# Attention rows written by fp32 transposes in groups of eight

### Which function is being tuned?

```python
def fox_attend(q, k, v, f_q, f_k, q_pos, k_pos):
    s = jnp.einsum('bqhd,bkhd->bhqk', q, k, preferred_element_type=jnp.float32)
    s = s + jnp.swapaxes(f_q, 1, 2)[..., :, None] - jnp.swapaxes(f_k, 1, 2)[..., None, :]
    s = jnp.where(k_pos[None, :] <= q_pos[:, None], s, -1e30)
    p = jax.nn.softmax(s, axis=-1)
    return jnp.einsum('bhqk,bkhd->bqhd', p.astype(v.dtype), v)

# prompt: q, k normed to fp32, f = cumsum(log_sigmoid(h @ w_f + b_f)) over the 1024 tokens
```

### Which lines change?

The columns of `negF` and `QS` now lie behind 64 zeroed columns of a wider tile. A row set is no longer made by a product with the identity that writes PSUM partitions 64 to 65 (or 64 to 67). Instead the last 64 + 2 (or 64 + 4) columns that end with the wanted ones are transposed, so that the wanted rows land on partitions 64 and up and other columns of the tile land on partitions 0 to 63. For the keys the four row transposes of a bank come first, and the four key transposes then overwrite partitions 0 to 63. For the shift only partitions 64 to 67 are read.

```diff
--- before.py
+++ after.py
@@ -160,8 +160,10 @@
         sNat = put("sNat", [NS, 3, 512])
         lf = put("lf", [P, NB + 1, NH])
         lft = put("lft", [P, NB + 1, NH])
-        negF = put("negF", [P, NB, NH, 2], F32R)
-        QS = put("QS", [P, NB, 4], F32R)
+        negF_led = put("negF_led", [P, HD + NB * NH * 2], F32R)
+        negF = negF_led[:, HD:].rearrange("p (b h r) -> p b h r", h=NH, r=2)
+        QS_led = put("QS_led", [P, HD + NB * 4], F32R)
+        QS = QS_led[:, HD:].rearrange("p (b r) -> p b r", r=4)
         prevT = put("prevT", [P, 4, 16])
         uOut = put("uOut", [P, 4, 10])
         rsq = put("rsq", [P, 2, 2 * NB])
@@ -1089,9 +1091,10 @@
                     pe.wait_ge(a_max, n) if c == 0 else pe.wait_ge(a_q2, 2 * g - 1)
                 bank = RING[c]
                 for b in range(4 * c, 4 * c + 4):
-                    o = ps[:, bank, (b % 4) * P:(b % 4 + 1) * P]
-                    turn(o[0:HD, :], QK[:, 1, b, g * HD:(g + 1) * HD])
-                    last = pe.matmul(o[HD:HD + 2, :], negF[:, b, g, :].bitcast(F32), ident[:, :], start=True, stop=True)
+                    at_row = 2 * (NH * b + g)
+                    turn(ps[0:HD + 2, bank, (b % 4) * P:(b % 4 + 1) * P], negF_led[:, at_row:at_row + HD + 2].bitcast(F32))
+                for b in range(4 * c, 4 * c + 4):
+                    last = turn(ps[0:HD, bank, (b % 4) * P:(b % 4 + 1) * P], QK[:, 1, b, g * HD:(g + 1) * HD])
                 last.then_inc(a_tk, 1)
 
             def queries_turned(g, c):
@@ -1130,8 +1133,7 @@
                     pe.wait_ge(a_shift, h + 1)
                 bank = RING[(16 + c) % 3]
                 for b in range(4 * c, 4 * c + 4):
-                    last = pe.matmul(ps[HD:HD + 4, bank, (b % 4) * P:(b % 4 + 1) * P], QS[:, b, :].bitcast(F32), ident[:, :],
-                                     start=True, stop=True)
+                    last = turn(ps[0:HD + 4, bank, (b % 4) * P:(b % 4 + 1) * P], QS_led[:, 4 * b:4 * b + HD + 4].bitcast(F32))
                 last.then_inc(a_again, 1)
 
             def scores_turned(h, p):
@@ -2089,6 +2091,8 @@
                          op1=ALU.subtract))
 
             dve.wait_ge(setup_pe, 2)
+            dve.memset(negF_led[:, 0:HD].bitcast(F32), 0.0)
+            dve.memset(QS_led[:, 0:HD].bitcast(F32), 0.0)
             dve.memset(QS[:, :, 0:2].bitcast(F32), 1.0)
             dve.memset(sc[:, :, PAGES, :], NEG)
             link(dve.memset(peaks[:, :, :], NEG))
```

### What did one profiled run look like?

One profiled execution on the slowest core, in us unless ns is written; L12 is line 12 of the kernel. 1 busy time (PEld: TensorE's weight loads), 2 busy tenths in 40 slices (PEclk: granted clock), 3 DMA queues, 4 the chain that ended last, 5 costly groups with the idle time before them and its releaser, 6 DMA issues.

```text
span 2876.2 us, 42218 instructions
## 1 busy us (share of the span) xinstructions
PE 2768.0 (96%) x16931; PEld 2495.9 (87%) x16931; DVE 1328.4 (46%) x2130; ACT 551.7 (19%) x861; POOL 885.6 (31%) x490
## 2 busy tenths in 40 slices
PE   5999989999999999999998999999999999999998
PEld 3899955557899999999998999944999999999998
DVE  4215767773463434343437114166354443544445
ACT  4200014442231100100113123144140001010100
POOL 2322245553223232323232332200232324333330
PEclk9999989999999999999999999999999999999999
DMA  8311167776313223223112123141311111111111
GB/s 318 120 42 44 47 222 241 243 256 216 103 59 106 71 89 102 67 96 110 37 52 96 45 74 110 30 149 64 111 37 45 52 36 51 36 58 41 47 44 59
DMA packets 208122, 275.34 MB, mean 96 GB/s; under 512 B 10742, under 2 KB 152713, under 8 KB 201068
## 3 DMA queue, kind: packets, MB, share of 16 engines
q1 hardware_dynamic: 204812, 255.89, 27.2%
q10 hardware_dynamic: 3024, 16.88, 1.5%
q0 software_dynamic: 144, 0.52, 0.0%
HBM read 245.24 MB, written 28.04 MB: 95 GB/s over the span
## 4 chain that ended last, share of the span: by engine, by line
PE 90%; DVE 5%; ACT 2%; issue 1%; DMA 1%; SPq 0%; DVEq 0%; ACTq 0%
PE ps L863 69%; PE ps L881 4%; PE ps L849 2%; PE ps L1161 2%; PE ps L1005 1%; PE ps L1186 1%; DVE xT L1873 1%; PE ps L1094 1%; PE ps L1313 1%; PE ps L1121 1%; PE ps L1302 1%; PE ps L1146 1%; PE ps L1341 1%; PE ps L912 1%; PE ps L1320 1%
## 5 line engine op out<-in xcount | busy, mean ns | idle before, releaser
L764 POOL CAST whi<-stage 128x1024 fp32r<-128x1024 f32 x194 | 207.5, 1070 | 1762.6 <-PE ps L863 1297.9
L863 PE MATMUL ps<-hh,whi 128*128 128x344 f32 x2832 | 608.5, 323 | 6.2 <-issue 2.5
L863 PE MATMUL ps<-hl,whi 128*128 128x344 f32 x2832 | 602.2, 321 | 0.0
L863 PE MATMUL ps<-hh,wlo 128*128 128x344 f32 x2832 | 598.4, 320 | 0.0
L765 POOL TENSOR_TENSOR wlo<-stage,whi 128x1024 fp32r<-128x1024 f32 x194 | 519.4, 2677 | 15.5
L863 PEld LDWEIGHTS ps<-hh,whi 128*128 128x128 f32 x2832 | 475.1, 188 | 26.9 <-issue 25.2
L863 PEld LDWEIGHTS ps<-hl,whi 128*128 128x128 f32 x2832 | 480.2, 189 | 0.0
L863 PEld LDWEIGHTS ps<-hh,wlo 128*128 128x128 f32 x2832 | 472.5, 188 | 0.0
L863 PE MATMUL ps<-hid_hi,whi 128*128 128x344 f32 x1536 | 330.8, 323 | 10.7 <-DVE xT L1873 10.7
L1894 DVE TENSOR_TENSOR tmp<-tmp 128x1032 f32<-128x1032 f32 x64 | 81.4, 1271 | 532.3 <-ACT tmp L1504 532.3
L863 PE MATMUL ps<-hid_lo,whi 128*128 128x344 f32 x1536 | 326.2, 320 | 0.0
(11 more groups left out here) (342 smaller groups left out, 2539.6 us busy)
## 6 DMA issues: line engine op xcount, KB each, us to landing
stage<-in_w_ff_dram SPq DMA_DIRECT2D x128, 512.0 KB, 3.9
kpages<-in_cache_k_dram SPq DMA_DIRECT2D x128, 256.0 KB, 3.8
vpages<-in_cache_v_dram SPq DMA_DIRECT2D x128, 256.0 KB, 3.8
ada_late<-in_w_ada_dram SPq DMA_DIRECT2D x32, 1024.0 KB, 5.4
stage<-in_w_in_even_dram SPq DMA_DIRECT2D x25, 512.0 KB, 3.9
stage<-in_w_in_odd_dram SPq DMA_DIRECT2D x25, 512.0 KB, 3.9
xstore<-xT ACTq DMA_DIRECT2D x2, 4128.0 KB, 12.6
xT<-xstore SPq DMA_DIRECT2D x2, 4128.0 KB, 13.3
```

The lines of the kernel that those rows point to most:

```text
L764: link(pool.tensor_copy(whi[:, u.c % 4, :], stage[:, u.c % 2, :]))
L863: last = pe.matmul(ps[:, 3 * t.par + c, 0:CH], w, x[:, c * CH:(c + 1) * CH], start=(k == 0 and q == 0), stop=(k == n - 1 and q == 2))
```

### What were the times without the change?

| what | value |
|---|---|
| time, median of 3 runs | 2874.97 us (2873.2 to 2877.28) |
| span of the profiled execution, first to last instruction | 2876.2 us |
| mean granted clock of the tensor engine | 0.983 |
| TensorE busy (matmul) | 2768.0 us, 96% |
| TensorE busy (weight load) | 2495.9 us, 87% |
| VectorE busy | 1328.4 us, 46% |
| ScalarE busy | 551.7 us, 19% |
| GpSimd busy | 885.6 us, 31% |

### What was predicted before the run?

The tensor engine was taken to set the pace in the head loop. Seven key sets and eight shift sets give 17.5 + 7 = about 25 us, less 3 us given back: 2853 us, range 2845 to 2864 us.

### Did it help?

Change in run time: -0.66%.

The kernel takes 2855.46 us (median of four runs, 2850.81 to 2857.24) against 2874.09 us for the kernel before (four runs). The ratio is 0.9934 with a 95% interval of 0.9922 to 0.9945: 18.6 us, 0.66%, faster. The profiled executions differ by more, 2853.3 against 2876.2 us. About 2 us of that lies ahead of the first key transposes and 2 to 3 us behind the attention, where nothing was changed.

The account below looks back on a forecast made before the run.

Parts of the forecast that it names:

- The claim that the extra columns cost nothing: Key and shift sets: 66- and 68-column transposes run at 0.11 us each; otherwise 0.31 us or more, about 2885 us.
- The saving per key set: Key transposes and rows of a head: 4.3 us becomes 1.8 us, 2.5 us off, 17.5 us over seven sets.
- The saving per shift set: Eight shift products of a head: 1.84 us becomes 0.9 us, 0.9 us off, 7 us over eight sets.
- The amount given back at the start of a head: Head start: VectorE's own work becomes the limit and takes 0.3 to 0.5 us a head off the gain, 3 us in all.
- the first key set is hidden by other work: Key set ahead of the first head: other work hides it, so only seven key sets count towards the gain.
- the faster loading would fit: Cached key pages in the head loop: they must come about a tenth faster than 261 GB/s, which should still fit.

### Why was the prediction right?

The forecast was 2853 us, between 2845 and 2864; the kernel took 2855.46 us, 18.6 us less than before.

The main cause is tensor engine time at the start of each attention head, and it comes in three parts. A steady head, from one shift set to the next and without disturbance, fell from 33.17 to 30.55 us. With the row products merely grouped ahead of the key transposes it took 31.78 us: 1.39 us of the 2.62 was the price of mixing products and transposes one by one. With the key rows as transposes and the shift rows still as products it took 31.08 us: another 0.70 us from the key rows' shorter work (1.20 us off the set, 0.50 of it given back). The shift rows gave the last 0.53 us. With the transposes ungrouped the head stayed at 30.50 to 30.56 us, so the order matters only as long as the rows are products. Whether it is the kind of operation or its writing from partition 64 up that makes the mixture dear, no run separates.

The claim that the extra columns cost nothing held. Wide transposes of 66 and 68 columns start 0.11 us apart, like those of 64, where a product took 0.23 us in a row of its kind and a mixed pair 0.54 us. The Trainium skill, Perfetto Trace Analysis, section Transposes, asks to use the transpose operation for logical transposes in place of a standard matmul; this case agrees, with the two paces just given.

The saving per key set was put at 2.5 us and measured 2.63 us (4.30 to 1.67). The saving per shift set was put at 0.9 us: its work did fall to half (1.84 to 0.92 us by the pace of the transposes), but the next product now waits 0.24 us for ScalarE's copy of the shift, and only 0.53 us came through. That term was mis-sized.

The amount given back at the start of a head was put at 0.3 to 0.5 us, and VectorE was named as the engine that limits it. Both were off. It is mostly ScalarE: the chain of waits runs along its exponential, denominators and copies for about 8 us, and the tensor engine idles 0.56 us before the first scores of the next head's new keys and queries (0.29 before) and loses 0.28 us in the query set. With the second copies on ScalarE cut from 512 to 16 columns, two undisturbed heads took 29.90 and 30.00 us in place of 30.55. With the 0.39 us that the shift lost, a head gave back 0.94 of the 3.55 us of work removed.

The step that failed outright was that the first key set is hidden by other work. VectorE and ScalarE stood waiting for that set, and from the first key transpose to the first shift the time fell from 28.2 to 24.8 us, 3.4 us. The granted clock was low there (0.67 between 380 and 400 us in the kernel before), and the set took 6.7 us (382.92 to 389.60) in place of the 4.30 us in a head: it was dearer, not cheaper.

That error was covered by one in the other direction, so that the total came within 3 us of the forecast partly by luck. All of the steady heads gained, but in the profiled execution head 2 did not (33.18 before, 33.40 after) and head 7 lost 0.9 us. Late in head 1 VectorE fell behind: it waited 0.93 us for GpSimd's product of a key page, then small operations stretched over GpSimd's work, and early in head 2 the tensor engine stood for 0.98 us at the sequence's output products. The windows of that stretch of the kernel after (columns PE, PEld, DVE, ACT, POOL busy, then the granted clock, DMA share, GB/s):

```profile
470.00:472.00 2.00, 1.02 (x8) 0.67 (x7) 1.34 (x4) 1.53 (x4) 1.62 (x1) 1.00 0.79 267
...
474.00:476.00 2.00, 2.00 (x9) 1.66 (x8) 1.41 (x3) 1.48 (x4) 2.00 (x1) 0.50 0.82 300
```

Behind the pause the granted clock fell to the lower of its two levels, 1.2 GHz, and the key set took 2.58 us (472.34 to 474.92) in place of 1.67. So the head with a pause of one microsecond is nearly three longer than a steady one (33.40 against 30.55 us). With the shift rows alone put back to products no head was disturbed, and from the first shift set to the last masking that kernel took no longer (241.5 us) than the kernel after (242.1 us): the disturbances cost about as much as the shift rows had gained. That kernel's total was 10 us longer, and nearly all of that lies in the feed-forward loop (622.9 against 613.0 us). The forecast had allowed for late pages and judged that the faster loading would fit; on average it did (277 against 261 GB/s), but VectorE's reserve at the end of a head shrank. It used to wait 2.0 us for the tensor engine there, and in the steady heads of the kernel after it waits 0.6 to 0.9 us or not at all, so any longer delay of VectorE now reaches the tensor engine.

Head 7's clock also fell to 0.50, from 627 to 630 us, with only a wait of 0.24 us ahead of it. Heads 3 to 6 have the same transposes and the same short wait and kept a granted clock of 1.00. What separates them was not found.

### What carries over to other kernels?

Rows that must land on high partitions can be had from a transpose of a wider piece that ends with the wanted columns, with the lower rows overwritten afterwards; with 66 or 68 columns it costs no more than one of 64, and it spares both half of the time of a product in fp32 and the price of standing next to transposes. When work is taken off the engine that sets the pace, first read how long each other engine waits for it: a wait of 2 us that shrinks below 1 us is the reserve that the change has used up. Judge a small effect by the stretch that it acts on, since here the total of one variant moved by 10 us while its attention as a whole moved by less than 1 us.

### What was not expected of the hardware?

A product between transposes is dearer than either alone: 0.54 us for a pair whose members take 0.23 and 0.11 us in rows of their own kind. What in the engine costs the 0.2 us is not shown by these runs, nor whether the products' writing to partition 64 and up has a part in it.

Small operations of VectorE stretch over GpSimd's work. The timeline of the kernel after in head 1 has one of each (start us, us, engine, line, operation):

```profile
464.17 2.35 POOL L788 TENSOR_TENSOR kpages<-kpages,qbc 128x1024 f32<-128x1024 f32 x1 [2.22 <-DMA kpages<-in_cache_k_dram]
...
464.40 2.16 DVE L2172 TENSOR_SCALAR QS_led<-peak 128x8 fp32r<-128x8 f32 x1
...
466.59 0.94 DVE L2173 SCALAR_TENSOR_TENSOR QS_led<-peak,QS_led 128x8 fp32r<-128x8 f32 x1
```

The first takes 0.17 us when it meets no GpSimd product; here it ends as that product ends. The second, 0.18 us alone, lasts over the copy that GpSimd does next. The Trainium skill, SBUF — State Buffer, section Who interferes with whom, says that VectorE and GpSimd share a pair of ports under an exclusive lock, that a tensor_scalar can take it and whichever issues later then blocks fully, and that a VectorE operation with two inputs in SBUF contends with a GpSimd one that reads SBUF. The rows agree: 2.16 us against 0.17 for the first operation, and both end within 0.04 us of GpSimd's.

The pauses of the tensor engine marked issue in the feed-forward loop, up to 2.92 us, differ between kernels whose loop is the same. With the shift rows alone put back to products they sum to 7.1 us (2.0 in the kernel after), the granted clock falls to 0.50 behind the two longest, and that part of the program takes 622.9 us against 613.0.
